# Depthwise convolution with 20 of 31 taps on TensorE's column tiles, stacking transfers from two engines, and a variance about the mean of four chunks

## The edit

It sets `PB` to 5 for every chunk (it was 3 for six chunks, then 4 and 7), so that VectorE keeps eleven taps with ScalarE's one. Half of a chunk's 16 stacking transfers are issued by ScalarE, ahead of the next slab's high half. The variance is no longer taken from centred chunks: the mean of chunks 0 to 3 (the pivot) is formed while the later chunks still run, each chunk's squared distance from it is summed as the chunk comes out, and the square of the offset between the mean and the pivot is subtracted at the end. The centring is spread over the steps that follow.

```diff
-PB = [3] * 6 + [4, 7]
+PB = [5] * KD
+PIVOT = 4
+CENTRED = {5: (0, 1, 2), 6: (3, 4, 5), 7: (6,)}
...
+        def restack(queue, c, groups):
+            queue.wait_ge(u_done, c + 1)
+            if c >= 2:
+                queue.wait_ge(tapp_done, c - 1)
+            n = S + PB[c] - 1
+            for g in groups:
+                for j in range(4):
+                    at = TV[c] + PB[c] * j
+                    queue.dma_start(u_blk[32 * j:32 * j + 32, c % 2, g, 0:n],
+                                    u[32 * g:32 * g + 32, c % 2, at:at + n]).then_inc(ublk_s[c % 2], 16)
...
@@ sync
                 load(N_CONV + c + 2, mix_in[c + 2, :, :])
-                restack(c)
+                restack(sp, c, (0, 1))
...
@@ scalar
+            def distance(c):
+                act.wait_ge(cen_done, c + 1)
+                act.activation(prod[:, c, :], prod[:, c, :], ACT.Square).then_inc(sq_done, 1)
             for c in range(KD):
                 act.wait_ge(slab_done, N_CONV + c + 1)
                 act.activation(act_tmp[:, c % 2, :], pair[c % 2][1], ACT.Sigmoid, bias=vcol("b_in", KD + c)) \
                     .then_inc(sig_done, 1)
-                if c < KD - 1:
-                    hi(N_CONV + c + 2)
...
                 act.activation(v_odd[:, :], u[:, c % 2, 1:1 + S], ACT.Copy, scale=dw[:, c, 1:2]).then_inc(tap_one, 1)
-            hi(N_OUT + 1)
-            for c in range(KD):
-                square(2, c, v[:, c, :], vc_done, c + 1)
+                restack(act, c, (2, 3))
+                hi(N_CONV + c + 2)
+                for b in CENTRED.get(c - 1, ()):
+                    distance(b)
+            distance(KD - 2)
             table()
+            distance(KD - 1)
             root(2)
...
@@ vector
+            def from_pivot(c):
+                dve.wait_ge(pivot_done, 1)
+                dve.wait_ge(v_done, c + 1)
+                dve.scalar_tensor_tensor(out=prod[:, c, :], in0=pivot_row, scalar=-1.0 / (PIVOT * P), in1=v[:, c, :],
+                                         op0=ALU.mult, op1=ALU.add).then_inc(cen_done, 1)
...
                 taps(c, 0, 1)
                 if c < KD - 1:
                     lo(N_CONV + c + 2)
-                taps(c, 1, min(TV[c], 13))
-                if 1 <= c < KD - 1:
+                taps(c, 1, 5)
+                if c >= 1:
                     combine(c - 1)
-                taps(c, min(TV[c], 13), TV[c])
+                if c == 5:
+                    dve.wait_ge(pivot_done, 1)
+                    dve.tensor_copy(pivot_col, pivot_ps).then_inc(pivot_kept, 1)
+                for b in CENTRED.get(c, ()):
+                    from_pivot(b)
+                taps(c, 5, TV[c])
...
+            lo(N_OUT + 1)
             combine(KD - 1)
+            from_pivot(KD - 1)
             dve.wait_ge(mean_done, 1)
-            for c in range(KD):
-                dve.scalar_tensor_tensor(out=v[:, c, :], in0=mean_row, scalar=-1.0 / D, in1=v[:, c, :], op0=ALU.mult,
-                                         op1=ALU.add).then_inc(vc_done, 1)
-            dve.wait_ge(sq_done, KD * 2 + 6)
-            dve.tensor_tensor(prod[:, 4, :], prod[:, 4, :], prod[:, 5, :], ALU.add).then_inc(lns_step, 1)
...
-            lo(N_OUT + 1)
+            centre(0)
+            centre(1)
...
             factor(2)
+            centre(3)
+            centre(4)
...
@@ tensor
+            def pivot():
+                pe.wait_ge(vsum_step, PIVOT - 1)
+                pe.matmul(pivot_row, ones[:, :], v_sum[:, :], start=True, stop=True)
+                token_sums(pivot_ps, v_sum, True, True).then_inc(pivot_done, 1)
```

More of the change, by code:

```diff
@@ L113, in trunk @@
         gt = sb("gt", [P, KD])
-        st = sb("st", [P, 24])
+        st = sb("st", [P, 32])
         eps_col = st[:, 22:23]
@@ L173, in trunk @@
         mean_row = ps[:, 7, :]
+        pivot_row = ps[:, 6, :]
+        ln_sq, ln_sum = ps[:, 4, 0:4], ps[:, 0, 0:4]
+        pivot_ps = ps[:, 7, 0:4]
+        pivot_col, off_sq = st[:, 24:28], st[:, 28:32]
         zps = ps[:, :, :].rearrange("p b s -> p (b s)")
@@ L198, in trunk @@
         ss_step = sem("ss_step")
-        lns_step = sem("lns_step")
+        pivot_done = sem("pivot_done")
+        pivot_kept = sem("pivot_kept")
+        cen_done = sem("cen_done")
+        lnsum_done = sem("lnsum_done")
+        off_step = sem("off_step")
         stat_done = sem("stat_done")
@@ L295, in ss_steps @@
         def ss_steps(m):
-            return 6 * m - (3 if m > 2 else 0)
+            return 6 * m
         def t_buf(c):
@@ L363, in _ @@
             ffn_loads(0)
[L365 to L375, removed]
             for c in range(2):
@@ L455, in v_add @@
                     pool.wait_ge(vsum_step, c - 1)
+                if c == PIVOT:
+                    pool.wait_ge(pivot_done, 1)
                 a = v[:, 0, :] if c == 1 else v_sum[:, :]
@@ L471, in tap_matrices, with distance_add @@
                     ALU.mult).then_inc(tapw_done, 1)
+            def distance_add(c):
+                pool.wait_ge(sq_done, KD * 2 + c + 1)
+                if c > 1:
+                    pool.wait_ge(ss_step, ss_steps(2) + c - 1)
+                a = prod[:, 0, :] if c == 1 else ss[:, :]
+                pool.tensor_tensor(ss[:, :], a, prod[:, c, :], ALU.add).then_inc(ss_step, 1)
             tap_matrices(0)
@@ L478, in _ @@
                     v_add(c - 1)
[L480 to L485, removed]
+                for b in CENTRED.get(c - 1, ()):
+                    if b >= 1:
+                        distance_add(b)
+            distance_add(KD - 2)
             for m in range(3, 6):
@@ L527, in square @@
                 act.wait_ge(ready, value)
-                if m == 2:
-                    act.activation(prod[:, c, :], src, ACT.Square).then_inc(sq_done, 1)
-                    return
                 if c >= 2:
@@ L540, in root @@
             def root(m):
+                if m == 2:
+                    act.wait_ge(vec_step, 4 * m + 1)
+                    act.activation(st[:, 4:8], st[:, 0:4], ACT.Sqrt).then_inc(sqrt_done, 1)
+                    return
                 act.wait_ge(stat_done, m + 1)
@@ L763, in ada_take, with centre @@
                 dve.tensor_tensor(dst, ada_ps.rearrange("p (n b) -> p n b", b=2)[:, :, 0], b, ALU.add).then_inc(mod_done, 1)
+            def centre(c):
+                dve.scalar_tensor_tensor(out=v[:, c, :], in0=mean_row, scalar=-1.0 / D, in1=v[:, c, :], op0=ALU.mult,
+                                         op1=ALU.add).then_inc(vc_done, 1)
             def factor(m):
                 vv, sd, y0, y1 = st[:, 0:4], st[:, 4:8], st[:, 8:12], st[:, 16:20]
-                dve.wait_ge(sqrt_done, m + 1)
-                dve.tensor_scalar(vv, row[:, 0:4], 1.0 / D, EPS, ALU.mult, ALU.add).then_inc(vec_step, 1)
+                if m == 2:
+                    dve.wait_ge(stat_done, m + 1)
+                    dve.wait_ge(off_step, 3)
+                    dve.scalar_tensor_tensor(out=vv, in0=ln_sq, scalar=1.0 / D, in1=off_sq, op0=ALU.mult,
+                                             op1=ALU.subtract).then_inc(vec_step, 1)
+                    centre(2)
+                    dve.wait_ge(sqrt_done, m + 1)
+                else:
+                    dve.wait_ge(sqrt_done, m + 1)
+                    dve.tensor_scalar(vv, row[:, 0:4], 1.0 / D, EPS, ALU.mult, ALU.add).then_inc(vec_step, 1)
                 dve.reciprocal(y0, sd).then_inc(vec_step, 1)
@@ L959, in _ @@
                 dve.tensor_tensor(v[:, c, :], v[:, c, :], v_odd[:, :], ALU.add).then_inc(vodd_done, 1)
-            combine(KD - 2)
+            lo(N_OUT + 1)
             combine(KD - 1)
+            from_pivot(KD - 1)
             dve.wait_ge(mean_done, 1)
-            for c in range(KD):
-                dve.scalar_tensor_tensor(out=v[:, c, :], in0=mean_row, scalar=-1.0 / D, in1=v[:, c, :], op0=ALU.mult,
-                                         op1=ALU.add).then_inc(vc_done, 1)
-            dve.wait_ge(sq_done, KD * 2 + 6)
-            dve.tensor_tensor(prod[:, 4, :], prod[:, 4, :], prod[:, 5, :], ALU.add).then_inc(lns_step, 1)
[L970 to L976, removed]
-            lo(N_OUT + 1)
+            centre(0)
+            centre(1)
+            dve.wait_ge(lnsum_done, 1)
+            dve.wait_ge(pivot_kept, 1)
+            dve.scalar_tensor_tensor(out=off_sq, in0=pivot_col, scalar=-D / (PIVOT * P), in1=ln_sum, op0=ALU.mult,
+                                     op1=ALU.add).then_inc(off_step, 1)
+            dve.wait_ge(off_step, 1)
+            dve.scalar_tensor_tensor(out=off_sq, in0=off_sq, scalar=1.0 / D ** 2, in1=off_sq, op0=ALU.mult,
+                                     op1=ALU.mult).then_inc(off_step, 1)
+            dve.wait_ge(off_step, 2)
+            dve.tensor_scalar(off_sq, off_sq, EPS, None, ALU.subtract).then_inc(off_step, 1)
             factor(2)
+            centre(3)
+            centre(4)
             dve.wait_ge(row_done, 3)
@@ L983, in _ @@
                         dve.wait_ge(h_done, h_parts(2) + c - 3)
```

(38 more changed lines are left out.)

## What the kernel has to compute

```python
def conformer_conv(h, w_in, b_in, dw, dw_b, ln_g, ln_b, w_out, b_out):
    u = jax.nn.glu(h @ w_in + _bc(b_in, 3), axis=-1)
    v = lax.conv_general_dilated(              # 31 taps, one filter per channel, causal
        u, dw[:, None, :].astype(u.dtype), window_strides=(1,),
        padding=[(CONV_WIDTH - 1, 0)],
        dimension_numbers=("NWC", "WIO", "NWC"),
        feature_group_count=D_MODEL) + _bc(dw_b, 3)
    v = jax.nn.silu(layer_norm(v, ln_g, ln_b))
    return v @ w_out + _bc(b_out, 3)
```

## Baseline

| what | us |
|---|---|
| median of three runs | 2182.45 (2181.28 to 2185.62) |
| the profiled execution: time, span | 2181.42, 2179.3 |
| TensorE matmul, busy | 2068.8 (95%) |
| VectorE, busy | 1116.9 (51%) |
| ScalarE, busy | 665.1 (31%) |
| GpSimd, busy | 240.8 (11%) |
| gate of chunk 0, gate of chunk 7: start | 458.39, 576.58 |

### Its profile

One profiled execution on the slowest core, in us unless ns is written; L12 is line 12 of the kernel. 1 busy time (PEld: TensorE's weight loads), 2 busy tenths in 40 slices (PEclk: granted clock), 3 DMA queues, 4 the chain that ended last, 5 costly groups with the idle time before them and its releaser, 6 DMA issues.

```text
span 2179.3 us, 24009 instructions
## 1 busy us (share of the span) xinstructions
PE 2068.8 (95%) x9434; PEld 1673.4 (77%) x9434; DVE 1116.9 (51%) x1276; ACT 665.1 (31%) x744; POOL 240.8 (11%) x142
## 2 busy tenths in 40 slices
PE   5999999988679999999999999999999999999999
PEld 5888888765357888888788888877788877888887
DVE  7555554489665555532555432254459934333322
ACT  2332231232153232222332222232247733222211
POOL 1100001111112000001100000110015521000000
PEclk9999999999889999999999999999989999999999
DMA  8444442434412454432344322322100031222222
GB/s 325 161 190 170 179 182 111 170 100 117 117 58 100 189 192 165 172 123 99 116 189 171 145 86 93 106 92 92 59 1 1 1 116 60 94 96 96 83 95 91
DMA packets 45413, 261.74 MB, mean 120 GB/s; under 512 B 6544, under 2 KB 7056, under 8 KB 20528
## 3 DMA queue, kind: packets, MB, share of 16 engines
q1 hardware_dynamic: 45360, 261.02, 33.2%
HBM read 250.47 MB, written 2.10 MB: 116 GB/s over the span
## 4 chain that ended last, share of the span: by engine, by line
PE 90%; DVE 4%; issue 2%; ACT 2%; DMA 1%; SPq 1%; POOL 0%; DVEq 0%; ACTq 0%
PE ps L1154 27%; PE ps L1156 26%; PE ps L1155 26%; PE ps L1175 3%; PE ps L1442 2%; PE ps L1329 2%; PE ps L1182 1%; DVE act_tmp L752 1%; ACT w L523 1%; DMA raw<-down_d 1%; PE ps L1363 1%; PE ps L1240 1%; DVE ada_acc L752 0%; PE ps L1421 0%; PE ps L1239 0%
## 5 line engine op out<-in xcount | busy, mean ns | idle before, releaser
L1154 PE MATMUL ps<-h_hi,w 128*128 128x512 f32 x1680 | 666.5, 397 | 1.4 <-DVE h_lo L1113 1.4
L1156 PE MATMUL ps<-h_hi,w 128*128 128x512 f32 x1680 | 662.9, 395 | 0.0
L1155 PE MATMUL ps<-h_lo,w 128*128 128x512 f32 x1680 | 662.7, 394 | 0.0
L1154 PEld LDWEIGHTS ps<-h_hi,w 128*128 128x128 f32 x1680 | 316.5, 188 | 84.2 <-issue 10.4
L1156 PEld LDWEIGHTS ps<-h_hi,w 128*128 128x128 f32 x1680 | 316.4, 188 | 73.9
L1155 PEld LDWEIGHTS ps<-h_lo,w 128*128 128x128 f32 x1680 | 316.6, 188 | 72.4
L739 DVE TENSOR_TENSOR w<-raw,w 128x1408 fp32r<-128x1408 f32 (+1 forms) x100 | 187.7, 1877 | 243.2 <-ACT w L523 243.2
L523 ACT ACTIVATE w<-raw 128x1408 fp32r<-128x1408 f32 (+1 forms) x100 | 157.0, 1570 | 502.2 <-PE ps L1156 404.1
L1154 PE MATMUL ps<-g_hi,w 128*128 128x512 f32 x704 | 274.6, 390 | 2.2 <-DVE w L739 2.2
L1155 PE MATMUL ps<-g_lo,w 128*128 128x512 f32 x704 | 274.0, 389 | 0.0
L1156 PE MATMUL ps<-g_hi,w 128*128 128x512 f32 x704 | 274.0, 389 | 0.0
(11 more groups left out here) (176 smaller groups left out, 1968.2 us busy)
## 6 DMA issues: line engine op xcount, KB each, us to landing
raw<-up_d SPq DMA_DIRECT2D x88, 1024.0 KB, 6.2
ada_raw<-ada_d SPq DMA_DIRECT2D x64, 1024.0 KB, 4.7
raw<-down_d SPq DMA_DIRECT2D x64, 704.0 KB, 4.1
raw<-mix_d SPq DMA_DIRECT2D x28, 1024.0 KB, 4.8
stage<-ada_d SPq DMA_DIRECT2D x12, 1024.0 KB, 12.2
u_blk<-u SPq DMA_DIRECT2D x96, 64.2 KB, 2.0
x<-x_t_d SPq DMA_DIRECT2D x2, 1024.0 KB, 17.6
out_t<-x SPq DMA_DIRECT2D x8, 256.0 KB, 5.0
```

The costliest lines, as they stand in the source:

```text
L1154: pe.matmul(dst, a_hi_, b_hi_, start=start, stop=False, skip_group_check=True)
L1155: pe.matmul(dst, a_hi_, b_lo_, start=False, stop=False, skip_group_check=True)
L1156: return pe.matmul(dst, a_lo_, b_hi_, start=False, stop=stop, skip_group_check=True)
```

## Timing with the edit

The edit cost 0.65% of the run time.

The kernel became slower: 2198.11 us (2195.79 to 2198.96) against 2183.66 us in the same set of runs, a ratio of 1.0065, 95% interval 1.0048 to 1.0082. The profiled execution has a span of 2195.8 us (2179.3 before). In the set of runs of the experiments, one of the eight executions of the kernel before took 5703 us; the ratios leave it out.

The account below looks back on a forecast made before the run. VectorE was taken to set the convolution stage's pace at 16.9 us a chunk, with TensorE waiting. From 2182 us, the loop adds 13 to 19 and the tail returns 12: near 2187 us, range 2163 to 2213.

Parts of the forecast that it names:

- TensorE gets two more taps of most chunks: Convolution stage: work moved to TensorE takes eight steps off VectorE, 5.3 to 5.9 us a chunk.
- Eight issues on ScalarE take about 5 us: Convolution loop: stacking transfers issued ahead of the next high half, priced from SyncE's 10.00 us for sixteen.
- issues much cheaper on ScalarE: Rival: TensorE bounds the loop at about 15.8 us a chunk, time 2163 us; chance of faster 0.38.
- two engines hindering each other: Rival in issuing transfers: a chunk takes up to 23 us, time passes 2210 us; no separate chance given.
- A chunk grows from 16.9 to between 18.2 and 19.0 us: Gate to gate: issues 5.0, high half 1.92, low half 2.28, nine taps 6.0, additions 1.3, plus smaller terms.
- The odd tap: Term of the chunk's sum in the convolution loop, after the issues begin: up to 0.7 us.
- The stage (gate of chunk 0 to gate of chunk 7) adds 13 to 19 us in all: Convolution loop: seven longer chunk steps add 9 to 15 us, the distances from the pivot about 4 more.
- the distances from the pivot: Variance work inside the convolution loop: about 4 us more, in chunks 5 and 6.
- The tail gives 12 us back: Behind the loop: wait before last taps falls some 4 us, fewer taps save about 2, variance about 7 less 1.
- The sum, 4.6 us slower: Whole kernel: 2182 us plus 13 to 19 minus 12, near 2187 us; chance of slower 0.48.
- The other side: Cheap ScalarE issues: TensorE bounds the loop, stage loses 8 us, tail 12, time 2163 us; chance of faster 0.38.

## Review

### Why the prediction was right in direction and too small in size

The main cause of the slowdown is the order on ScalarE: eight stacking transfers are issued there, 5.13 us, between the gate of a chunk and the high half of the next weight slab, and VectorE, which takes its entries in order, stands about 6.8 us in every chunk waiting for that high half. With the high half put back ahead of the issues and everything else of the change kept, the kernel took 2164.99 us instead of 2198.11; with that split of the issues as the only change to the old kernel it took 2224.86 us, against 2182.41. The forecast had this cost in its sum and saw the direction, with a chance of 0.48 for slower; it did not have the second wait that came of it.

- *TensorE gets two more taps of most chunks.* It is two more steps of four taps, so eight taps, as the sum has it for VectorE.
- *Eight issues on ScalarE take about 5 us, if they cost what they cost on SyncE.* Right: 5.13 us. The rivals, issues much cheaper on ScalarE or two engines hindering each other, are both refuted by 5.13 and 4.96 us side by side, where one engine alone took 10.00 for sixteen. The Trainium skill, in "DMA: Bandwidth & Descriptors", "Issuing engines are not separate DMA queues", says that issuing from several engines only saves the time on the sequencer that initiates a transfer, and calls that time usually small beside the transfer. The trace agrees with the first half: SyncE's share fell from 10.00 to 4.96 us. The second half fits it less well: an issue took about 0.6 us beside the 2.1 us that such a transfer took to land, and eight issues cost ScalarE more than making a high half, 1.91 us.
- *A chunk grows from 16.9 to between 18.2 and 19.0 us.* Nearly right: the first four took 18.1, 18.4, 19.65 and 19.6 us. The odd tap, for which the sum had up to 0.7 us, cost nothing, as it ran beside the issues. Where the chunk was longer, two VectorE taps ran beside GpSimd, each at about 1.76 us instead of 0.74, where the sum had about 1.0 us for one. The Trainium skill, in "SBUF — State Buffer", "SBUF: two separate sides", says that an operation of VectorE with two SBUF inputs and one of GpSimd that reads SBUF take an exclusive lock, and the later one waits for the whole of the earlier. The trace agrees: a tap that began 0.50 us into a GpSimd addition of 1.73 us ended 0.54 us behind it.
- *The stage (gate of chunk 0 to gate of chunk 7) adds 13 to 19 us in all, the distances from the pivot about 4 of them.* This is the step that failed: it grew by 25.4 us. What was missing is a wait. The pivot's matmul was put in the middle of the input product of chunk 5 on TensorE; it stood 15.04 us for a sum that VectorE, now late, had not reached, and the gate of chunk 5 came 8.37 us late. With the pivot moved behind that product the step from gate 4 to gate 5 fell from 27.3 to 18.8 us and the kernel took 2191.3 us, 6.8 less. Without these 8.4 us the stage grew by 17.0, inside the forecast. With the high half put back ahead of the issues the wait disappeared by itself, so it followed from the first.
- *The tail gives 12 us back.* Right: 12.7 us, of which 3.6 in the start of the last taps (forecast 4), 2.2 in their number (forecast 2) and 6.9 in the variance and centring (forecast 6).
- *The sum, 4.6 us slower.* Measured 14.5. The 8.4 us of the pivot are most of the gap of 9.9. In the two profiled executions another 1.1 us was already there at the gate of chunk 0 and 2.6 us came behind the first output product; the cause of these is open. The time lies inside the forecast's range of 2163 to 2213 us, but the upper end was there for two engines that hinder each other in issuing, and that did not happen: that it had room for the pivot's wait is luck.
- *The other side: if ScalarE did not hold up the loop, TensorE would set it at about 15.8 us a chunk, and the time would be 2163 us.* The condition was not met, but its price was right: with the high half ahead of the issues most chunks took 15.8 us and the kernel 2164.99.

### What to carry to other kernels

An issue of a transfer takes its time in the list of the engine that issues it, here 0.64 us each on ScalarE: count it at the length that the profile shows, and see what stands behind it in that engine's list and who waits for that in order. When an engine takes on issues, put the product that others wait for ahead of them. A matmul that waits for a late sum, put inside a product on the path, can make a delay upstream count again, here 8.4 us. A split of the issues is still worth a look: loads that stand behind them in the first engine's list start sooner.

### What the runs showed of the hardware that was not expected

TensorE's own taps became longer when the loop left it idle. In the changed kernel five taps of one chunk took 6.20 us where TensorE had stood idle for 2.03 us ahead of them, and as long in the chunk before, behind 2.12 us:

```profile
503.62 6.20 PE L1392 MATMUL ps<-u_blk,taps_w 128*32 128x512 f32 x40 [2.12 <-issue]
523.24 6.20 PE L1392 MATMUL ps<-u_blk,taps_w 128*32 128x512 f32 x40 [2.03 <-issue]
```

With the high half moved ahead of the issues, and no idle time ahead, they took 4.50 us:

```profile
485.77 4.50 PE L1392 MATMUL ps<-u_blk,taps_w 128*32 128x512 f32 x40
```

Over the 6.20 us from 523.24 on the granted clock was 0.72, so part of them ran at the lower of TensorE's two levels, 1.2 GHz; in the 5.6 us ahead of the idle time it was 1.00. Over the 4.50 us of the other run it was 1.00, which is 2.4 GHz throughout.
